# A two-layer hybrid encoder: set-up and first front in one stretch, earlier fetches for the mix, and the norms' inverse root as exponential of a logarithm

**Trace summary.** The page is one execution under the profiler, slowest core; times in us unless marked ns, Lnnn a source line. Parts: engine busy times, 40 slices in busy tenths (PEclk is TensorE's granted clock), DMA queues, the critical chain, the costliest instruction groups (busy, mean ns, idle before and its releaser), DMA issues.

```text
span 3080.6 us, 36678 instructions; the slowest of 8 cores (3056.4 to 3080.6 us)
## 1 busy us (share of the span) xinstructions
PE 2586.3 (84%) x12149; PEld 1167.2 (38%) x12149; DVE 1646.2 (53%) x2144; ACT 1176.9 (38%) x1634; POOL 247.0 (8%) x427
## 2 busy tenths in 40 slices
PE   4766747868999899987989769769999999999996
PEld 2422313433444343433434325324433444444443
DVE  4664723744567655656464637535666654244244
ACT  2232324635655523233312436535665233133121
POOL 1100100110000010000000000110000000000000
PEclk7988978989999999998999879979999999999998
DMA  6757566534322345353563675452322353334444
GB/s 206 252 169 214 192 144 134 150 98 90 70 40 61 83 64 140 62 103 60 101 122 69 171 149 135 116 139 40 65 61 38 86 122 76 67 64 80 98 103 116
DMA packets 167224, 334.92 MB, mean 109 GB/s; under 512 B 34488, under 2 KB 87552, under 8 KB 160896
## 3 DMA queue, kind: packets, MB, share of 16 engines
q0 software_dynamic: 63040, 178.55, 29.9%
q1 hardware_dynamic: 104000, 154.03, 16.7%
HBM read 374.61 MB, written 75.60 MB: 146 GB/s over the span
## 4 chain that ended last, share of the span: by engine, by line
PE 61%; DVE 13%; ACT 8%; DMA 6%; issue 6%; POOLq 3%; SPq 2%; DVEq 0%; POOL 0%; ACTq 0%
PE ps L806 14%; PE ps L820 11%; PE ps L677 10%; PE ps L683 5%; PE ps L508 4%; PE ps L695 4%; POOLq L431 3%; PE ps L739 2%; DVE arena L1200 2%; PE ps L591 2%; PE ps L600 2%; ACT arena L1044 1%; DMA arena<-adaw 1%; DVE arena L1212 1%; ACT arena L856 1%
## 5 line engine op out<-in xcount | busy, mean ns | idle before, releaser
L677 PE MATMUL ps<-arena 128*128 128x512 bf16 x2048 | 485.9, 380 | 19.0 <-ACT arena L1008 19.0
L820 PE MATMUL ps<-arena 128*128 128x512 bf16 x2048 | 462.6, 386 | 43.2 <-DVE arena L1617 42.7
L806 PE MATMUL ps<-arena 128*128 128x512 bf16 x2048 | 447.8, 380 | 17.1 <-DVE arena L1603 16.9
L1144 ACT ACTIVATE arena<-ps 128x512 f32<-128x512 f32 x256 | 153.1, 598 | 450.2 <-PE ps L806 440.0
L1603 DVE SCALAR_TENSOR_TENSOR arena<-ps,arena 128x512 bf16<-128x512 f32 x256 | 176.9, 692 | 258.1 <-ACT arena L1144 257.8
L820 PEld LDWEIGHTS ps<-arena 128*128 128x128 bf16 x2048 | 199.9, 99 | 297.5 <-issue 71.0
L1008 ACT ACTIVATE arena<-ps,arena 128x512 f32<-128x512 f32 x256 | 173.5, 687 | 356.2 <-PE ps L677 332.5
L677 PEld LDWEIGHTS ps<-arena 128*128 128x128 bf16 x2048 | 197.8, 97 | 267.7 <-issue 33.0
L806 PEld LDWEIGHTS ps<-arena 128*128 128x128 bf16 x2048 | 199.1, 97 | 261.2 <-issue 22.2
L683 PE MATMUL ps<-arena 128*128 128x512 bf16 x1024 | 264.7, 380 | 32.3 <-DVE arena L1448 28.4
L1448 DVE SCALAR_TENSOR_TENSOR arena<-arena,ps 128x512 f32<-128x512 f32 x192 | 131.6, 685 | 203.4 <-PE ps L683 105.6
(11 more groups left out here) (217 smaller groups left out, 3168.2 us busy)
## 6 DMA issues: line engine op xcount, KB each, us to landing
arena<-adaw POOLq DMA_DIRECT2D x48, 1024.0 KB, 7.8
arena<-wff POOLq DMA_DIRECT2D x72, 512.0 KB, 5.9
arena<-wff POOLq DMA_DIRECT2D x32, 1024.0 KB, 10.2
xscr<-arena SPq DMA_DIRECT2D x16, 1024.0 KB, 18.8
arena<-angscr SPq DMA_DIRECT2D x128, 128.0 KB, 3.1
arena<-yscr SPq DMA_DIRECT2D x32, 512.0 KB, 5.6
arena<-wgate POOLq DMA_DIRECT2D x64, 256.0 KB, 3.8
arena<-xscr SPq DMA_DIRECT2D x32, 512.0 KB, 4.5
```

The costliest lines, as they stand in the source:

```text
L677: mm = pe.matmul(banks[4 + t % 2], lhsT=B.wgb[w % 3][:, kc, :], rhs=B.hT[:, kc, tt * 512:(tt + 1) * 512], start=kc == 0, stop=kc == 7)
L806: mm = pe.matmul(banks[2 + g % 3], lhsT=B.w1b[fi % 2][:, kc, fc % 4 * 128:(fc % 4 + 1) * 128], rhs=B.h2[:, kc, t2 * 512:(t2 + 1) * 512], s ...
L820: mm = pe.matmul(banks[5 + o % 2], lhsT=B.w2b[di % 3][:, fc, :], rhs=B.f1[:, fc, t2 * 512:(t2 + 1) * 512], start=fc == 0, stop=fc == 15)
L1144: act.activation(out=B.fsq[g % 2], in_=banks[2 + g % 3], func=AF.Square).then_inc(f_act.sem, f_act.mark(l, g))
```

**Starting point.**

- median of 3 runs: 3077.36 us (3076.45 to 3085.33)
- the profiled execution, its own time: 3082.22 us
- its span (slowest core, 6; the others 3056.4 to 3078.9): 3080.6 us
- PE busy: 2586.3 us, 84%
- DVE, ACT, POOL busy: 53%, 38%, 8%
- mean granted PE clock, core 6: 0.930

**Computes.**

```
D_MODEL, BATCH, SEQ, DEPTH = 1024, 8, 2048, 2
def rmsnorm(x, g):
    r = rsqrt(mean(x * x, axis=-1) + 1e-6)
    return x * r * g
cond = silu(c)
for l in range(DEPTH):
    mod = cond @ ada_w[l] + ada_b[l]                    # (D) @ (D, 6 D)
    sh1, sc1, g1, sh2, sc2, g2 = split(mod, 6)
    h = rmsnorm(x, norm1_g[l]) * (1 + sc1) + sh1
    zp, zs, zr, zg, zm = split(h @ w_in[l])             # one input per branch
    ya = pool_mixer(zp)          # windowed means minus the token, per-group map
    yb = ssm_mixer(zs)           # complex diagonal state space, both directions
    yc = rglru_mixer(zr, zg)     # gated linear recurrence, both directions
    yd = gmlp_mixer(zm)          # spatial gating over chunks of 128
    merged = sum_k sigmoid(h @ w_gate[l]_k) * (y_k @ w_branch[l]_k)
    x = x + g1 * (merged @ w_out[l])
    h2 = rmsnorm(x, norm2_g[l]) * (1 + sc2) + sh2
    x = x + g2 * (square(relu(h2 @ w_ff1[l])) @ w_ff2[l])
return rmsnorm(x, final_g)
```

**Change tried.**

1. **Weights in HBM.** `ada_w` is laid out on the host as 24 pieces of 128 rows of 8 KB, the three parts of `w_in` as 128 rows each, so that a partition's part of a fetch is one run (before: runs of 1 KB for `ada_w`, 2 or 4 KB for `w_in`).
2. **Set-up.** POOL fetches x too, x and `awq` in turn. ACT alone copies the `mod` row (`act_mod`) and both halves of `xT`. The `mod` row has three buffers and two PSUM banks, and its turn into columns comes two steps later. `dve_params` of both layers stand ahead of the loop. A group of prep steps has 12 steps: DVE does the rounding itself. 20 of 48 steps lie in the set-up (before 28 of 52), from n = 7 on.
3. **Into the front.** POOL doesn't wait at the join that ends the set-up: when steps 20, 21 and 22 have freed their buffers, it fetches the second layer's first three `awq`, then `wss`. The block's `zs_tile` comes after the third of its six `mod` steps (before: after the sixth); in the first layer the copies out of PSUM follow there.
4. **To the mix.** `wgm` and `wpo` are fetched as soon as the memory under them is free, not after the last table. SP fetches `BT`, the first angles and `Ca`/`Cb` ahead of the join (`sp_first`), and `U` too.
5. **Norms.** `Ln`, then `Exp` with scale -0.5 on ACT, and no reciprocal on DVE.
6. `prep_at` puts the second layer's 48 steps a little earlier in the MLP's passes; SP writes `k_d` in four parts between the tables.

```
-            if n > 0: P.wait_ge(mod_ev, l, n - 1)                       # pe_mod
+            if n >= 2: P.wait_ge(mod_ev, l, n - 2)
...
+        def act_mod(P, l, n):
+            P.wait_ge(mod_mm, l, n)
+            if n >= 3:
+                P.wait_ge(mod_tr, l, n - 3)
+            P.e.activation(out=B.mrow[n % 3][0:1, :], in_=banks[6 - n % 2 * 2][0:1, 0:256], func=AF.Copy)...
...
-            P.e.activation(out=R.rt, in_=banks[0], func=AF.Sqrt, bias=B.epsc[:, 0:1], scale=1.0 / D)...
+            P.e.activation(out=R.rt, in_=banks[0], func=AF.Ln, bias=B.epsc[:, 0:1], scale=1.0 / D)...
+            P.e.activation(out=R.rt, in_=R.rt, func=AF.Exp, scale=-0.5)...
...
-            P.e.reciprocal(out=R.rt, in_=R.rt)...                        # dve_rms_rt
...
+                then(dve.tensor_scalar(out=whole, in0=turns, scalar1=MAGIC, scalar2=None, op0=ALU.add))
...
+        def sp_first(P, l):
+            P.wait_ge(h_ok, l, 0, 3)
+            P.wait_ge(xs_out, l, 7)
+            P.e.dma_start(out=B.rho, ...)
+            P.e.dma_start(out=B.BT[0]..., in_=bt_d[l, 0])
+            sp_angles(P, l, 0)
+            sp_angles(P, l, 1)
+            sp_outs(P, l, 0)
...
                 if l == 0:
-                    pool.dma_start(out=B.wss, ...)
-                    for n in range(24):
+                    for n in range(3):
+                        P.wait_ge(mod_mm, 0, 20 + n)
                         mod_weights(P, 1, n)
...
+                    P.wait_ge(a_k, 0, 3)
+                pool.dma_start(out=B.wgm, ...)
+                if l == 0:
+                    P.wait_ge(k_out, 0, 3, 14)
+                pool.dma_start(out=B.wpo, ...)
```

More of the change, by code:

```diff
@@ L94, in weights_in @@
             pv=dram_in(f"pv{l}", [PVROWS, 128]),
-            adaw=dram_in(f"adaw{l}", [D, 6 * D]),
-            win=dram_in(f"win{l}", [D, 3072]),
+            adaw=dram_in(f"adaw{l}", [24, 128, 2048]),
+            wpo=dram_in(f"wpo{l}", [128, 8 * 512]),
+            wss=dram_in(f"wss{l}", [128, 8 * 512]),
+            wgm=dram_in(f"wgm{l}", [128, 8 * 1024]),
             poolw=dram_in(f"poolw{l}", [4, 128, 128]),
@@ L563, in pe_front @@
                     pe_mod(P, l + 1, n)
-                    for s in steps_at(24 + n):
-                        pe_prep(P, 0, s // 13, s % 13)
-                zs_tile(tt)
-            for n in mods[24:]:
+                    for m in range(n - 1 if n % 3 > 0 else n, n if n % 3 < 2 else n + 1):
+                        for s in steps_at(24 + m):
+                            pe_prep(P, 0, s // 12, s % 12)
+                    if n % 6 == 2:
+                        zs_tile(tt)
+                if l + 1 == DEPTH:
+                    zs_tile(tt)
+            for n in (24, 25) if l + 1 < DEPTH else []:
                 pe_mod(P, l + 1, n)
@@ L769, in pe_program @@
             P.wait_ge(cond_ok, 0)
-            for i in range(25):
+            for i in range(26):
                 pe_mod(P, 0, i)
@@ L849, in act_rms_rt @@
                 P.wait_ge(r_xn, l, which, tt - 1, 7)
-            P.e.activation(out=R.rt, in_=banks[0], func=AF.Sqrt, bias=B.epsc[:, 0:1], scale=1.0 / D).then_inc(r_rt.sem, r_rt.mark(l, which, tt))
+            P.e.activation(out=R.rt, in_=banks[0], func=AF.Ln, bias=B.epsc[:, 0:1], scale=1.0 / D).then_inc(r_rt.sem, r_rt.mark(l, which, tt, "ln"))
+            P.wait_ge(r_rt, l, which, tt, "ln")
+            P.e.activation(out=R.rt, in_=R.rt, func=AF.Exp, scale=-0.5).then_inc(r_rt.sem, r_rt.mark(l, which, tt))
         def act_rms_h(P, l, which, tt, R, hT, col):
@@ L1185, in act_last @@
                     P.wait_ge(o_dve, "yn", n - 1)
-                act.activation(out=B.ort, in_=banks[0], func=AF.Sqrt, bias=B.epsc[:, 0:1], scale=1.0 / D).then_inc(o_act.sem, o_act.mark("rt", n))
+                act.activation(out=B.ort, in_=banks[0], func=AF.Ln, bias=B.epsc[:, 0:1], scale=1.0 / D).then_inc(o_act.sem, o_act.mark("ln", n))
+                P.wait_ge(o_act, "ln", n)
+                act.activation(out=B.ort, in_=B.ort, func=AF.Exp, scale=-0.5).then_inc(o_act.sem, o_act.mark("rt", n))
             elif what == "ot":
@@ L1205, in dve_rms_x @@
             sl = slice(tt * 512, (tt + 1) * 512)
+            P.wait_ge(r_rt, l, which, tt)
             for c in cs:
@@ L1637, in dve_last @@
             dve = P.e
-            if what == "recip":
+            if what == "first":
                 P.wait_ge(o_act, "rt", n)
-                dve.reciprocal(out=B.ort, in_=B.ort).then_inc(o_dve.sem, o_dve.mark("recip", n))
-                P.wait_ge(o_dve, "recip", n)
                 if n > 0:
@@ L1681, in pool_program @@
             for n in range(24):
+                if 3 <= n < 16:
+                    P.wait_ge(x_tr, n - 3, 1)
+                if n < 16:
+                    pool.dma_start(out=B.xtok[n % 3], in_=x_d[n * 128:(n + 1) * 128, :]).then_inc(x_in[n % 3].sem, x_in[n % 3].mark(n))
                 mod_weights(P, 0, n)
-            join(P, "pool", "setup")
+            pool.drain().then_inc(joined["pool"].sem, joined["pool"].mark("setup"))
             for l in range(DEPTH):
@@ L1934, in sp_program @@
                     sp_prep_in(P, l + 1, 0)
-                    for s in range(52):
-                        sp_prep(P, l + 1, s // 13, s % 13)
+                    for s in range(48):
+                        sp_prep(P, l + 1, s // 12, s % 12)
                     sp_prep_done(P, l + 1)
@@ L2011, in _prep_shared @@
         sh[f"pv{l}"] = np.ascontiguousarray(np.concatenate(rows, axis=0))
-        sh[f"adaw{l}"] = f(inp["ada_w"][l])
-        sh[f"win{l}"] = f(inp["w_in"][l])
+        sh[f"adaw{l}"] = np.ascontiguousarray(f(inp["ada_w"][l]).reshape(8, 128, 24, 256).transpose(2, 1, 0, 3).reshape(24, 128, 2048))
+        for name, a, b in (("wpo", 0, 512), ("wss", 512, 1024), ("wgm", 2048, 3072)):
+            sh[f"{name}{l}"] = np.ascontiguousarray(f(inp["w_in"][l])[:, a:b].reshape(8, 128, b - a).transpose(1, 0, 2).reshape(128, 8 * (b - a)))
         sh[f"poolw{l}"] = f(inp["pool_w"][l])
```

271 lines of the change are left out of this document (131 added, 140 removed).

**Predicted.** Ahead of the mix the kernel was taken to be bound by PE's waits, no engine being busier. Terms summed to 141.5 us, 140 after table loads: 2942 us profiled, 2937 median, range 2890 to 3000, the forecast's own 2905 to 2965.

**Effect.** Change in run time: -3.1%.

The changed kernel takes 0.9693 of the time of the kernel before (95% interval 0.966 to 0.9727): 2982.3 and 2989.3 us, some 94 us less. That lies in the range of 2890 to 3000, but 48 us above the 2937 that was forecast and outside the forecast's own 2905 to 2965. The sign held, and most of the waits that were to go went; a third of the forecast gain did not come.

A forecast was written before the change was run, and what follows sets the result against it.

The forecast's parts named there:

- A: Set-up: 213 to 163 us, -50, with 14 us added for DMA; range -30 to -60.
- B: First front: 215 to 180 us, -35; range -15 to -45.
- C: From the first front's end to the mix's first state: 61 to 42 us, -19; range -5 to -30.
- D: Second layer's start: -16 us, of it 10.8 from reciprocals and 5 from the BT wait; range -12 to -20.
- E: Norms in the MLPs and at the end: -13.5 us, 8 in the MLPs and 5.5 at the end.
- F: MLP: half of PE's 15.6 us wait behind group 2's BT goes, -8 us; range 0 to -15.
- Rival 2: To the mix: ACT's mod rows stand behind sines waiting for BTo or table writes; 60 us, 2997; chance 0.08.
- Rival 1: Set-up to the mix: DMA is the bound, 15 us in A and 10 in C; 2962 to 2975; chance 0.17.

The follow-up runs named there:

- the order alone: The changed kernel with the norm edit taken back (Sqrt on ACT, reciprocal on DVE), all moved work kept: 0.9811 of the kernel before.
- e4: The changed kernel with the 8 MB of x written behind the second group's four tables instead of ahead of them: 0.9692 of the kernel before.
- e6: The changed kernel with the front's preparation at 4 steps per 3 mod steps instead of 7 per 6: 0.9666 of the kernel before.
- e5: The changed kernel with POOL's drain ahead of the mix moved before the fetches of wpo, pmb, wgl and three small ones: 0.9698 of the kernel before.
- e8: The changed kernel with group 2's four table steps in the first layer's MLP three output tiles later: 0.9667 of the kernel before.
- e1: The kernel before with the norm edit alone (Ln and Exp on ACT, no reciprocal on DVE): 0.9867 of the kernel before.

**Why the prediction was right in its sign and range, and its gain half too large.**

That the total came out inside the stated range owes something to luck: the order was priced at twice what it gave, and the norms, at little more than half, made up for a part of it.

**A, 37 us of 50.** The removed waits are gone: x, DVE's row, and `adaw` (5.8 us in all up to 450 us, so the 14 us that I added for DMA were too many). The third step came 4 us later than put. What was missing is a row behind a sine, 11.7 us, which the prediction had as a rival and not in the sum, and what a wait costs behind its end. The 16 products behind that wait took 6.4 us instead of 3.6, at a granted clock of 0.50, the level of 1.2 GHz, after 11.7 us in which PE stood:

```profile
146.80:150.00 3.20, 3.18 (x8) 0.98 (x9) 2.57 (x7) 0.02 (x1) 0.00 (x0) 0.50 0.31 91
```

From 153.7 on the clock is 1.00 again. Three such groups (43.2, 67.7 and 146.8 us) cost 6 us more than at full clock. The forecast's 149 with 4, 6, 12 and 6 added is 177, and 176 was measured.

**B, 15 us of 35, and of these only some 5 by the order.** B held no gain of the norms, but in the first front the norm edit alone gives 12 us, the order alone 5. The 21.6 us for `adaw` and the three waits for `zs` went. The step that failed is "ACT ... holds PE about 5 us": that table waited 17.4 us behind the 8 MB of x, and PE 16.2. The squares behind six rows were put at 3.6 us three times and 11 us at the start; the four waits on them are 31.6 us, the largest 16.5, and the chain puts a BT write of 11.6 us just ahead of it. In e4 and e6 one of these waits shrinks and another grows: what is taken from the one place comes back at the next.

**C, nothing of 19.** Two parts failed. The last table was issued 15 us after PE's last product and not 11, and the last k write, for which `wpo` waits, landed 3 us later still. What holds them is no `mod` row, as the prediction had it, but the table of 368.05 that took 18.1 us to land, beside the 4 MB of `wgm`, whose fetch the change had put there (363.8 to 384.6). And the drain took 30 us, not 23. The prediction's "8 MB at 300 to 360 GB/s" is where the price came from. By the trace's packets, counting weights by the 4 bytes read, 8.9 MB were moved from 394 to 428 us, 262 GB/s. e5 speaks for the bytes and not a gate as what sets this start: with the gate gone, 5 of 15 us remained at the first state and none at the mix's end.

**D, 6 us of 16.** The wait for `BT` is gone, and PE goes from L603 at 1764.1 to the first state at 1773.0 in 9 us for 19. But the join comes later: the writes of `zs` now stand behind SP's early loads and land in 6.8 us for 2.6, SP issues U only then and joins behind it, and PE waits 11.7 us for SP, before 3.9. And the norms gave 3 us in four, not 11. The chain of the second front shows why:

```profile
1715.33 1.43 DVE arena L1228 x2
1716.79 1.79 issue
1718.58 0.71 ACT arena L866
```

DVE is through at 1716.8 and ACT starts at 1718.6: it squares the next block meanwhile, 3.6 us. Before, the reciprocal of 3.4 us lay beside those squares. Taking it out uncovered them: from PE's second product that waits for a copy of `zs` to its third it is 17.9 us for 18.8. Only the last round, with no squares in it, gained 2.9 (18.0 to 15.1).

**E, more than 13.5 us.** Alone, the edit gave 41 us with D's part, 12 of them in the first front, where neither D nor E had put anything. The MLPs gave 10 and 12 (6 and 12 by the median of the eight cores) where I had 8 for both. In pass 1's second half, where the first MLP's two norms stand, DVE's busy time fell from 51.2 to 44.6 us, and DVE is what PE waits for: 27.6 us in passes 0 and 1 before, 21.1 with the norm edit. In the changed kernel only the second MLP has all of its 12. That `Ln` and `Exp` share a table held: `Exp` starts 0.78 us behind `Ln`, and the trace has 71 loads, 69 before. The Trainium skill ("ScalarE: Activation LUTs", Table sets) has ln and exp in one set, and the trace agrees. The 2.66 us per switch to another set that it states (What ACT_TABLE_LOAD costs) are not seen: the activation starts 1.30 us behind the load's start here too (183.55 to 184.85).

**F, nothing of 8, and rather a loss.** With the norms alone this MLP takes 510.1 us on the slowest core, with both parts 517.7. Pass 3's wait of 15.6 us is gone, and pass 2 has one of 12.2 in its place, behind the same BT write: issued two tiles sooner it met the burst at its start (POOL's fetches at 1517.7 to 1519.6) and landed in 17.5 us for 21.6. I had halved the wait on the guess that it goes ahead of the burst. e8, which moves the tables behind it, gets the 10 us back.

**Not in any term:** 18 us in the mixes and branches (15 by the median of the eight cores). Of them e1 has some 11 by the norm edit; the rest goes with loads that have landed when the mix starts, which was not tried by itself.

**The rivals.** Rival 2 had the mechanism right. ACT waited at seven sines, 57 us in all, four times for a table (45.9 us) and three times for BT (11 us). PE lost 28 us directly at two of them, and some more through the squares behind a third. The prediction gave this a chance of 0.08 and left it out of its sum, and that is its largest gap. Its time, 2997, is 12 us off, the forecast's 48; that nearness is in part luck, as it takes over the forecast's other prices, too high for the order and too low for the norms. Rival 1 was right about the place, the mix's start, and wrong about the rest: no part of the set-up waited long for bytes. The Trainium skill ("DMA: Bandwidth & Descriptors", Where 436 GB/s comes from) puts the HBM limit of one core at about 358 GB/s. A slice of the set-up comes near it, 346 GB/s, but the stretch that decides ran at 262.

**What to carry to other kernels.**

A reordering that takes a wait away gives only what the next thing in line leaves over; before counting it, look on each engine for what stands directly behind the wait that remains, DMA landings of scratch writes above all, since the same write took 2 us alone and 20 us in company. Give a fetch that is to be early a gate that is early too: here one 128-word buffer in the wrong place held a fetch for 30 us. But ask as well what the early fetch will run beside: with the buffer moved, the join came only 3 us sooner. And price a shorter operation by what ran under its cover: the same 2.7 us were worth 1 us beside squares on another engine and about their full size on an engine that PE waited for.

**What the runs showed of the hardware that was not expected.**

- The same write took from 2 to 21 us, by what ran beside it. A table of 256 KB landed in 2.1 us with k writes of 32 B packets beside it and no fetch of POOL, in 2.8 to 6.4 us beside `adaw` without k writes, and in 12.7 and 18.2 us with both, while the DMA engines were busy for 0.72 and 0.86 of that time. How the two act together is open.
- A fetch that converts f32 in DRAM to bf16 is dearer than its bytes as written: a packet of 8 KB of `wpo`, converted, took 0.83 us at the median, one of 8 KB of `adaw`, not converted, 0.31 us. That is more than the factor of two between bytes read and bytes written. GB/s of such a stretch count what is written, and what is read in f32 has to be counted twice before they are compared.
- Moving a drain that seemed to cost 30 us was worth nothing, as the DMA engines stayed at 0.96 and 1.11 of their time.
